# A transformer layer on one core: the place of the compressed scores' exponential in ScalarE's program in sample attention

### Which function is being tuned?

```python
def nsa_sample(q, kv, cw, cache, page_table, win):
    ...
    full = jnp.concatenate([past, kv_rows.astype(past.dtype)], axis=1)
    q_pos = past_len + jnp.arange(DS)
    o_cmp, o_slc = nsa_global(q, full[:, :, 0], full[:, :, 1], full[:, :, 2], full[:, :, 3], q_pos, cw, False)
    ...
    o_win = local_attend(q, wk[:, :, 0], wk[:, :, 1], (diff >= 0) & (diff < WINDOW))
def nsa_global(...):
    ...
    o_cmp, p_cmp = cmp_attend(q, kc, vc, q_pos)          # softmax over 127 compressed keys
    ...
    idx, valid = select_blocks(p_cmp, q_pos, ns)         # top blocks by those probabilities
    ...                                                  # softmax over the 2056 keys of the full branch
```

### What was edited?

The exponential of `C_s`, with its wait, now stands between the key copies of piece 0 and the exponential of the last sequence's `S_s`. The copy of `PTcs` stays where it was. Nothing is changed in the other engines' programs.

```diff
                 if n is not None:
                     keys_copy(0)
+                    st = st2[par]
+                    act.wait_ge(s_sel, n * 12 + 3)
+                    act.activation(C_s[:, 0:NC_S], bank[4][:, 0:NC_S], ACT.Exp, scale=SCALE, bias=st[:, 3:4],
+                                   accum_out=st[:, 6:7]).then_inc(s_cexp, 1)
                 if b is not None:
                     exps(0)
                 if n is not None:
@@ -1111,10 +1115,6 @@
                 if b is not None:
                     exps(1)
                 if n is not None:
-                    st = st2[par]
-                    act.wait_ge(s_sel, n * 12 + 3)
-                    act.activation(C_s[:, 0:NC_S], bank[4][:, 0:NC_S], ACT.Exp, scale=SCALE, bias=st[:, 3:4],
-                                   accum_out=st[:, 6:7]).then_inc(s_cexp, 1)
                     act.wait_ge(s_selp, n * 3 + 1)
                     act.activation(PTcs[par][:, :], bank[7][0:NC_S, 0:P], ACT.Copy).then_inc(s_cexp, 1)
```

### What does the profiler show before the change?

How to read it: one execution, slowest core, us unless ns; L and a number is a source line. 1 busy time by engine, 2 the same in 40 slices (tenths; PEclk the granted TensorE clock), 3 DMA queues, 4 the chain that set the end, 5 groups by cost and what they waited for, 6 DMA issues and landing times.

```text
span 3231.0 us, 59701 instructions
## 1 busy us (share of the span) xinstructions
PE 3091.3 (96%) x22616; PEld 2849.1 (88%) x22616; DVE 1532.4 (47%) x2574; ACT 1177.5 (36%) x1755; POOL 431.4 (13%) x568
## 2 busy tenths in 40 slices
PE   7999999999999999999997788899799999999997
PEld 6888888899999999999995555899799999999997
DVE  5333335455453333333764555555544444444454
ACT  5333334232222333333773332333342332433432
POOL 5444442000010000001001223000000000000000
PEclk9999999999999999999997999899899999999998
DMA  8766665668787875654325889544344444444442
GB/s 260 257 188 212 190 216 176 212 209 284 240 291 240 288 252 191 209 181 150 99 65 188 295 300 350 189 162 156 104 156 144 142 156 155 138 148 156 151 138 85
DMA packets 429010, 623.82 MB, mean 193 GB/s; under 512 B 14311, under 2 KB 358312, under 8 KB 427328
## 3 DMA queue, kind: packets, MB, share of 16 engines
q1 hardware_dynamic: 372322, 411.16, 39.5%
q0 software_dynamic: 55696, 210.54, 19.7%
q10 hardware_dynamic: 864, 0.34, 0.0%
HBM read 603.26 MB, written 35.25 MB: 198 GB/s over the span
## 4 chain that ended last, share of the span: by engine, by line
PE 91%; DVE 3%; DMA 2%; issue 1%; SPq 1%; ACT 1%; DVEq 0%; POOLq 0%; POOL 0%; ACTq 0%
PE bank L1409 22%; PE bank L1410 21%; PE bank L1411 21%; PE bank L1336 4%; PE bank L1334 4%; PE bank L1335 4%; PE bank L1277 3%; PE bank L1365 2%; PE bank L1597 2%; PE bank L1645 1%; PE bank L1605 1%; PE bank L1298 1%; PE bank L1636 1%; DMA sb_raw<-in_w_in 1%; PE bank L1554 1%
## 5 line engine op out<-in xcount | busy, mean ns | idle before, releaser
L1929 DVE TENSOR_TENSOR sb_w_lo<-sb_raw,sb_w_hi 128x1024 fp32r<-128x1024 f32 x592 | 724.3, 1225 | 678.9 <-ACT sb_w_hi L950 651.8
L1409 PE MATMUL bank<-sb_act_hi,sb_w_hi 128*128 128x320 f32 x3200 | 1003.2, 314 | 27.1 <-DVE sb_act_lo L1956 17.5
L1410 PE MATMUL bank<-sb_act_hi,sb_w_lo 128*128 128x320 f32 x3200 | 993.2, 310 | 0.0
L1411 PE MATMUL bank<-sb_act_lo,sb_w_hi 128*128 128x320 f32 x3200 | 993.1, 310 | 0.0
L950 ACT ACTIVATE sb_w_hi<-sb_raw 128x1024 fp32r<-128x1024 f32 x592 | 624.1, 1056 | 850.6 <-PE bank L1411 830.0
L1409 PEld LDWEIGHTS bank<-sb_act_hi,sb_w_hi 128*128 128x128 f32 x3200 | 605.3, 189 | 40.3 <-issue 29.5
L1410 PEld LDWEIGHTS bank<-sb_act_hi,sb_w_lo 128*128 128x128 f32 x3200 | 605.2, 189 | 0.0
L1411 PEld LDWEIGHTS bank<-sb_act_lo,sb_w_hi 128*128 128x128 f32 x3200 | 604.7, 189 | 0.0
L1876 DVE TENSOR_TENSOR sb_keyT_lo<-bank,sb_keyT_hi 128x512 fp32r<-128x512 f32 x256 | 176.7, 692 | 304.5 <-ACT sb_keyT_hi L887 304.3
L1409 PE MATMUL bank<-sb_hid_hi,sb_w_hi 128*128 128x320 f32 x1024 | 316.4, 309 | 0.0
L1410 PE MATMUL bank<-sb_hid_hi,sb_w_lo 128*128 128x320 f32 x1024 | 316.4, 309 | 0.0
(11 more groups left out here) (372 smaller groups left out, 3348.9 us busy)
## 6 DMA issues: line engine op xcount, KB each, us to landing
sb_raw<-in_w_mlp SPq DMA_DIRECT2D x64, 2048.0 KB, 8.5
sb_raw<-in_w_in SPq DMA_DIRECT2D x60, 2048.0 KB, 8.3
sb_ada_half<-in_w_ada POOLq DMA_DIRECT2D x64, 1024.0 KB, 8.0
sb_ada_raw<-in_w_ada SPq DMA_DIRECT2D x16, 2048.0 KB, 14.6
sb_krow<-in_cache_nsa_kv SPq DMA_DIRECT2D x128, 256.0 KB, 4.7
sb_vrow<-in_cache_nsa_kv POOLq DMA_DIRECT2D x128, 256.0 KB, 5.9
sb_raw<-in_w_conv_proj SPq DMA_DIRECT2D x8, 2048.0 KB, 8.2
sb_raw<-in_w_attn_proj SPq DMA_DIRECT2D x8, 2048.0 KB, 8.2
```

Source lines behind the costliest of these rows:

```text
L1409: mm(out, w_hi[:, buf, k, :], x_hi[:, kk, :], start=(kk == 0), stop=False)
L1410: mm(out, w_lo[:, buf, k, :], x_hi[:, kk, :], start=False, stop=False)
L1411: last = mm(out, w_hi[:, buf, k, :], x_lo[:, kk, :], start=False, stop=(kk == KT - 1))
L1929: V.tensor_tensor(w_lo[:, buf], raw[:, (t // 2) % 2, CH * ch:CH * ch + CH, P * (t % 2):P * (t % 2) + P], w_hi[:, buf].bitcast(F32), ALU.su ...
```

### What were the times without the change?

| what | value |
|---|---|
| median of 3 runs | 3227.72 us (3227.57 to 3228.06) |
| the profiled execution's own time, and its span | 3232.6 us, 3231.0 us |
| PE, DVE, ACT busy over the span | 96%, 47%, 36% |
| PE, DVE, ACT busy from 1785 to 1997 us, in six steps of sample attention | 176.26, 121.72, 66.46 of 212 us |
| granted PE clock from 1785 to 1997 us | 0.94 |
| granted PE clock from 1887 to 1889, 1889 to 1895, 1897 to 1901 us | 0.90, 0.50, 1.00 |
| `C_s` exponential, its accumulator read, median of 8 | 357 ns, 198 ns |
| table load of ScalarE ahead of the first `C_s` exponential, once, at 1751.8 us | 1283 ns |

### What was predicted before the run?

The prediction took each step as bound by VectorE's vnew copies, then a chain of TensorE work giving nothing back. Seven steps 15.4 us, first step about 2, clock about 1: 3227.7 + 18.4 = 3246 us, between 3239 and 3253.

### Faster or slower?

The edit cost 0.67% of the run time.

The changed kernel takes 3249.51 us (median of four runs, 3247.82 to 3250.64) against 3227.64 us before (four runs, 3224.77 to 3228.06): 21.9 us or 0.67% slower, ratio 1.0067 with a 95% interval from 1.0055 to 1.0079.

What follows compares the result with a forecast made beforehand.

Steps and rivals of the forecast that it cites:

- An earlier `C_s` releases nothing: Before the turn of C_s: TensorE's 2.06 us idle waits for VectorE's vnew copies, not the exponential; 16.5 us over eight steps.
- The rival way to 3213 us: Turn of C_s held by its exponential; earlier one removes 2.06 us idle in seven steps; faster by over 0.2%: chance 0.03.
- ScalarE's key copy comes 2.7 us later, VectorE's last one 2.2 us: Key copies behind the large exponential: the bias wait delays them, and the turn of C_s 2.2 us; seven steps, 15.4 us.
- the half microsecond of TensorE's wait for VectorE's bank: At the key copies: TensorE loses about half a microsecond of waiting there, so 2.7 us delay becomes 2.2 us.
- The first step loses 2 us to its table load: First step, without large exponential: the 1.28 us table load now stands in front of the key copies, about 2 us.
- The clock costs about 1 us more: TensorE's clock: longer idling may keep it at 0.50 somewhat longer, about 1 us in all.

### Why was the prediction right?

The forecast of 3246 us, between 3239 and 3253, held the measured 3249.51 us, and its mechanism is the one that the runs bear out. Three of its terms were mis-sized: two gave 3.7 us too much, the third, by one pair of traces, 4.7 us too little. That they nearly cancel is luck. So is part of the hit itself: the terms as measured in the traces sum to 19.3 us, and of the 21.9 us between the medians 2.6 us are not placed.

**Main cause.** The change makes ScalarE wait 2.18 us in each of seven steps for VectorE's bias of the compressed scores, in front of a large exponential whose inputs are there already and of the key copies behind that one. TensorE needs the bank that those key copies free: it idles 2.69 us for it where it had idled 0.51 us for another, and the copies of `vnew` and the turn of `C_s` come behind it. This made seven steps 13.5 us longer up to the turn of `C_s`, and behind the turn, where TensorE then ran slower, the traces differ by 5.7 us. Shown by three runs beside a kernel before of 3228.69 us: the wait added alone, with the exponential left in its old place, took 3248.18 us; the same wait with the two key copies moved in front of the large exponential took 3229.15 us; the changed order with the bias made early enough that ScalarE does not wait took 3225.46 us.

**"An earlier `C_s` releases nothing."** Right. TensorE waited 2.06 us for VectorE's copies of `vnew` in front of the turn of `C_s` in all eight steps, before and after, 16.5 us in sum both times. With `C_s` moved up by one place and nothing held up the kernel took 3228.06 us, the time of before. The rival way to 3213 us, in which the exponential was what the turn waited for, is out.

**"ScalarE's key copy comes 2.7 us later, VectorE's last one 2.2 us."** Right in kind; the turn of `C_s` moved by 1.9 us, from 9.94 to about 11.85 us behind the turn of the new values. That makes 13.5 us in seven steps (82.87 less 69.36 us) where 15.4 was forecast. Measured from the turn of the new values, ScalarE's key copy moved by 2.64 us (5.42 to 8.06), as forecast, and VectorE's last one by 1.90 us (7.92 to 9.82). So 0.74 us was covered, not only the half microsecond of TensorE's wait for VectorE's bank (0.51 us); the other 0.23 us is that the last two key turns, started apart, took 0.66 us each and now, back to back, 1.09 us together.

**"The first step loses 2 us to its table load."** Too much: that step grew by 0.16 us (10.15 to 10.31 us), at a granted clock of 0.76 before and 0.83 after, so that a little more is hidden in it; in the kernel with the two key copies in front of the large exponential, whose first step is the same program as after the change, it took 10.63 us, at 0.76 again. The forecast put the whole load in front of the key copies. The timeline of the changed kernel shows it running while the bias was still being made:

```profile
1746.79 1.28 ACT L1109 ACT_TABLE_LOAD   x1
...
1748.02 0.15 DVE L2251 TENSOR_SCALAR sb_st<-sb_st 128x1 f32<-128x1 f32 x1
1748.21 0.37 ACT L1109 ACTIVATE sb_C_s<-bank,sb_st 128x127 f32<-128x127 f32 x1
```

The load ends at 1748.07 and the bias is there at 1748.17, so the load fell in time in which ScalarE would have waited for the bias anyway.

**"The clock costs about 1 us more."** This was the term that was too small. Behind the turn of `C_s` the steps got 5.7 us longer in sum (219.82 to 225.48 us), with nothing changed there. Of this 3.6 us is TensorE taking longer over the same matmuls (192.9 and 196.4 us busy, from rounded rows), which is put down to the lower clock shown below; the other 2 us or so is idle time whose cause was not isolated. The direction is firm and the size is not: in two kernels in which TensorE stood over 2 us for the key copies it was busy 196.4 and 197.1 us there, in four in which it did not 189.2 to 193.0 us, and among these four the whole sum varied from 215.7 to 220.4 us. Their idle time alone varied from 24.7 to 27.4 us, so 2 us more idle time is no larger than that scatter. The sum of the seven steps up to the turn, the first step and these is 13.51 + 0.16 + 5.66 = 19.33 us, by one trace of each kernel; the medians differ by 21.9 us.

The clock fell as follows. Granted clock by windows in one step of the changed kernel (columns: stretch, length, busy time of PE, PEld, DVE, ACT, POOL, granted clock, DMA share, GB/s):

```profile
1892.00:1894.70 2.70, 0.04 (x1) 0.00 (x0) 1.16 (x3) 2.68 (x5) 0.00 (x0) 1.00 1.01 381
1894.70:1895.80 1.10, 1.07 (x8) 0.86 (x8) 0.00 (x0) 0.38 (x1) 0.00 (x0) 0.97 1.04 372
1895.80:1897.90 2.10, 0.04 (x2) 0.05 (x1) 1.94 (x4) 0.93 (x3) 0.00 (x0) 0.50 0.94 304
1897.90:1900.00 2.10, 2.10 (x9) 0.44 (x9) 0.00 (x0) 0.28 (x1) 0.00 (x0) 0.50 0.74 249
1900.00:1902.00 2.00, 2.00 (x13) 1.77 (x10) 0.25 (x1) 0.11 (x1) 0.00 (x0) 0.50 0.72 233
```

TensorE idled, worked for 1.1 us, idled again, and was at 0.50 (1.2 GHz instead of 2.4) from then until 1902, though it worked from 1897.90 on. Before the change a step had one idle time above 2 us there, the one in front of the turn of `C_s`, and the turn took 347 ns in seven steps and 552 ns in one; after the change seven steps had two of them, and the turn took 540 to 552 ns in all eight, that is, every step reached it at the low clock (the first step too, which had idled only 0.71 us for the key copy). With only the wait added it was seven turns of eight, in the three kernels of the experiments in which TensorE did not stand long for the key copies two or three of eight. The Trainium skill ("TensorE: Matmul & The Clock Gate", Part 1) says the same in general: the gate opens with activity and closes in idle time, between 1.2 and 2.4 GHz. This trace agrees, with 0.97 from 1894.70 to 1895.80, while TensorE worked, and 0.50 in the idle time behind it.

ScalarE did not take up the large exponential while the small one waited. The Trainium skill ("PSUM — Partial Sum Buffer", section "Engine vs sequencer instructions") states that the queues of ScalarE, VectorE and GpSimd are strictly first in, first out. The trace agrees: the large exponential's bias was ready at 1889.15 and ScalarE free at 1889.57, and it began at 1892.10.

### What carries over to other kernels?

Before an instruction is moved up in an engine's program, look at two things in the timeline: when its last input arrives, and which instructions behind it are ready before that. From when the engine gets to the instruction until that input arrives, the whole engine idles, and the delay reaches the end of the kernel through whichever of the held instructions frees something for the busiest engine. Here these were copies of keys out of a bank, 0.6 us each, and not the 2 us exponential. Before all that, look at whether the reader of the moved result waits for it at all; here it waited for another engine in eight steps of eight.

If such a move is wanted, its input has to come early too, or the short instructions that free banks have to go first; both took the loss away here (3225.46 and 3229.15 us against 3249.51 us, the kernel before 3228.69 us).

### What was not expected of the hardware?

The table load of 1283 ns does not wait for the semaphore that the exponential behind it waits for: it ran from 1746.79 us in the changed kernel, while the instruction that makes the value started at 1748.02; with the key copies moved in front it ran from 1748.26 us, that instruction from 1749.38. Before the change it lay between a key copy and the exponential (1751.80 to 1753.09), where it delayed nothing that ended last either: the copies of `vnew` ended after the exponential.

Letting TensorE idle 2.69 us in a step where it had idled 0.51 us cost 13.5 us in seven steps directly, and TensorE was busy 3.6 us longer over the same matmuls behind that: a quarter on top, in stretches where the program was not changed. The quarter is from one trace of each kernel; against the other kernels in which TensorE did not stand long for the key copies (189.2 to 193.0 us busy) it could be up to twice as much.
